# Feed-forward layers as seven products of quarter matrices in two phases, on one Trainium2 core

## The edit

Each of the two matrix products is cut into quarters and made by the seven products of Strassen's scheme (in Winograd's form, with shared sums) instead of eight. That needs sums of quarters of the weights, of the turned activations and of the products, with the high and low parts of each sum made anew. Up and down no longer alternate. In the first phase 16 chunks make the squared activations (as quarters 11, 21, 22, and the sums s1 to s4 in which quarter 12 appears), and all seven are stored to a new scratch in DRAM, 256 KB each. In the second phase the down product runs in four stages of eight turns: three stages with two products a turn and one with one. Each turn loads two chunks of one or two of the stored kinds and the matching quarters of the down weights, which are loaded seven quarters in all; the sums of weights are made in place. Products of several stages stay in PSUM, and between the stages VectorE gates them and adds them to x. x itself is stored to DRAM tile by tile during the output projection and loaded back in the second phase. The subtractions for the up weights move from GpSimd to VectorE. The loads for the mixer of layer 1 and for the second block are placed among or behind the last turns.

```diff
-SCRATCH_2 = {"hn": (1024, 1024), "sums": (1024 + 128, 1024)}
+SCRATCH_2 = {"hn": (1024, 1024), "sums": (1024 + 128, 1024), "hidden": (FFC, 7, P, 512)}
...
+def sp_keep_x(k, l, t):
+
+    k.sp.wait_ge(k.S.out_dve.at("x", l, t, 1))
+    k.nc.sync.dma_start(k.d["x_res"][at(t), :], k.outs.x[:, t, :]).then_inc(*x_stored(k, t).dma("kept", l))
+
+
 def sp_output(k, l):
     nc, S_, E, V, d = k.nc, k.S, k.sp, k.outs, k.d
     before_output(k, E, l)
-    sp_ff_start(k, l)
+    sp_up(k, l, 0)
     for t in range(1, NT):
         E.wait_ge(S_.out_pe.at("turn", l, t - 1, 1))
         nc.sync.dma_start(V.mixed, d["mixed"][at(t), :]).then_inc(*S_.mixed_in.dma(l, t))
+        if t >= 2:
+            sp_keep_x(k, l, t - 2)
+    sp_keep_x(k, l, NT - 2)
     E.wait_ge(S_.out_pe.at("out", l, NT - 1, 1))
-    sp_down(k, l, 0)
     sp_up(k, l, 1)
+    sp_keep_x(k, l, NT - 1)
 
 
...
         act_normed(k, l, t + 1)
         if t == 2:
-            act_up_high(k, l, 0)
+            act_up_high(k, l, 0, 1)
+    act_up_high(k, l, 0, 2)
+    act_up_high(k, l, 0, 5)
+    act_up_high(k, l, 0, 6)
     act_normed(k, l, NT - 1)
     act_normed_turned(k, l, NT - 2)
     act_normed_turned(k, l, NT - 1)
+    for p in (5, 6, 3, 7, 4):
+        act_right_high(k, l, p)
+        if p in (3, 7, 4):
+            act_up_high(k, l, 0, p)
 
...
+def dve_right_sums(k, l, tiles):
+
+    S_, E, v, h4 = k.S, k.dve, k.nc.vector, k.outs.h4
+    cols = slice(tiles[0] % 4 * P, (tiles[-1] % 4 + 1) * P)
+    b11, b12, b21, b22, t2 = h4[:, 0, 0, :, cols], h4[:, 0, 1, :, cols], h4[:, 1, 0, :, cols], h4[:, 1, 1, :, cols], k.ff.right[6][:, :, cols]
+    E.wait_ge(S_.out_dve.at("lo", l, tiles[-1] % 4 // 2), S_.out_dve.at("h0", l, tiles[-1]))
+    v.tensor_tensor(b11, b12, b11, ALU.subtract).then_inc(*S_.out_dve.up("t1", l, tiles[-1]))
+    E.wait_ge(S_.out_act.at("h1", l, tiles[-1]), S_.out_dve.at("t1", l, tiles[-1]))
+    v.tensor_tensor(t2, b22, b11, ALU.subtract).then_inc(*S_.out_dve.up("t2", l, tiles[-1]))
+    v.tensor_tensor(b12, b22, b12, ALU.subtract).then_inc(*S_.out_dve.up("t3", l, tiles[-1]))
+    E.wait_ge(S_.out_dve.at("t2", l, tiles[-1]))
+    v.tensor_tensor(b21, b21, t2, ALU.subtract).then_inc(*S_.out_dve.up("t4", l, tiles[-1]))
 
...
+            dve_first_low(k, l, t - 4)
+        if t == 5:
+            dve_right_sums(k, l, (4, 5))
+    k.dve.wait_ge(k.S.out_pe.at("high", l, NT - 1))
+    dve_up_sum(k, l, 0, 5)
+    dve_up_sum(k, l, 0, 6)
+    dve_up_low(k, l, 0, 2)
+    dve_up_low(k, l, 0, 5)
     dve_residual(k, l, NT - 1)
     dve_high_turned(k, l, NT - 2)
     dve_normed(k, l, NT - 1)
-    dve_low(k, l, NT - 2)
-    dve_normed_turned(k, l, NT - 1)
+    dve_right_sums(k, l, (6,))
+    dve_up_sum(k, l, 0, 3)
+    dve_up_sum(k, l, 0, 7)
+    dve_up_low(k, l, 0, 6)
+    dve_high_turned(k, l, NT - 1)
+    dve_right_sums(k, l, (7,))
+    for p in (5, 6, 3, 7, 4):
+        dve_right_low(k, l, p)
+        if p in (3, 7, 4):
+            dve_up_low(k, l, 0, p)
 
...
+
+
+
+LEFT_AT = {2: 26624, 5: 27648, 6: 28672, 3: 29696, 7: 30720, 4: 31744}
+RIGHT_LOW = {5: 8192, 7: 10240, 4: 12288, 3: 14336, 6: 32768}
+RIGHT_HIGH = {5: 16384, 6: 18432, 7: 20480, 4: 22528, 3: 24576}
+PASS = FFC // 2
+TURNS = 4 * PASS
...
+def sp_hidden(k, l, kind, n):
+
+    k.nc.sync.dma_start(k.d["hidden"][n, KINDS.index(kind)], hidden_place(k, kind, n)).then_inc(*hidden_stored(k, kind).dma(l, n))
+
+
+def sp_up_late(k, l, n):
+
+    S_, E = k.S, k.sp
+    E.wait_ge(S_.up_act.at("u21", l, n))
+    sp_hidden(k, l, "21", n)
+    E.wait_ge(S_.up_dve.at("s4", l, n))
+    sp_hidden(k, l, "s4", n)
+
+
+def sp_up_chunks(k, l):
+    S_, E = k.S, k.sp
+    for n in range(FFC):
+        if n > 0:
+            sp_up_late(k, l, n - 1)
+        if l + 1 < DEPTH:
+            sp_ada_unit(k, l + 1, n)
+        E.wait_ge(S_.up_act.at("u11", l, n))
+        sp_hidden(k, l, "11", n)
+        if n + 2 < FFC:
+            E.wait_ge(S_.up_dve.at("low", l, n, 4), S_.up_act.at("high", l, n, 4))
+            sp_up(k, l, n + 2)
+        if n == FFC - 1:
+            sp_down(k, l, 0)
+        E.wait_ge(S_.up_dve.at("s3", l, n))
+        sp_hidden(k, l, "s3", n)
+        E.wait_ge(S_.up_act.at("u22", l, n))
+        sp_hidden(k, l, "22", n)
+        E.wait_ge(S_.up_dve.at("s1", l, n))
+        sp_hidden(k, l, "s1", n)
+        E.wait_ge(S_.up_dve.at("s2", l, n))
+        sp_hidden(k, l, "s2", n)
+    sp_up_late(k, l, FFC - 1)
+
...
+def raw_slot(part, q):
+
+    return q % 3 if part < 2 else 3 if q == 0 else (q - 1) % 3
+
+
+def parts(q):
+
+    return (0, 1, 2, 3) if q < 3 * PASS else (0, 1)
+
...
+def sp_down_part(k, l, q, part):
+    S_, E, V = k.S, k.sp, k.ff
+    stage, s = q // PASS, q % PASS
+    what = LOADED[stage][part]
+    if part % 2 == 0:
+        src = k.d["hidden"][2 * s:2 * s + 2, KINDS.index(what)].rearrange("c p n -> p c n")
+        for n in (2 * s, 2 * s + 1):
+            E.wait_ge(hidden_stored(k, what).at(l, n))
+    else:
+        j, half = what
+        src = k.d["w_mlp_down"][l].rearrange("(c j p) n -> j p c n", j=2, p=P)[j][:, 2 * s:2 * s + 2, at(half, 512)]
+    if part == 1 and stage == 0:
+        E.wait_ge(S_.up_pe.at(l, FFC - 1, (1, 2, 4, 4)[s // 2]))
+        place = V.kept[s]
+    else:
+        raw_free(k, E, l, part, q)
+        place = V.raw[part][raw_slot(part, q)]
+    k.nc.sync.dma_start(place, src).then_inc(*down_arrived(k, part, q).dma(l, q))
+
+
+def sp_down(k, l, q):
+    for part in parts(q):
+        sp_down_part(k, l, q, part)
+
...
+def sp_back_x(k, l, t):
+
+    S_, E = k.S, k.sp
+    E.wait_ge(S_.down_pe.at(l, 0, 3), x_stored(k, t).at("kept", l))
+    if t >= 4:
+        for kind in KINDS:
+            E.wait_ge(hidden_stored(k, kind).at(l, FFC - 1))
+    k.nc.sync.dma_start(k.ff.x[:, t, :], k.d["x_res"][at(t), :]).then_inc(*x_stored(k, t).dma("back", l))
+
+
+def sp_store_x(k, l, t):
+    k.sp.wait_ge(k.S.down_dve.at("x", l, t))
+    k.nc.sync.dma_start(k.d["x_res"][at(t), :], k.ff.x[:, t, :]).then_inc(*x_stored(k, t).dma(l))
 
...
 def sp_ff(k, l):
     before_ff(k, E, l)
     if l + 1 < DEPTH:
         load_gains(k, l + 1, k.nc.sync)
...
+    sp_up_chunks(k, l)
+    for q in range(1, TURNS):
+        sp_down(k, l, q)
+        if q == 4:
+            for t in range(NT):
+                sp_back_x(k, l, t)
+        if l + 1 < DEPTH and q == 3 * PASS + 2:
+            sp_mixer_am(k, l + 1)
+        if l + 1 < DEPTH and q == 3 * PASS + 4:
+            sp_mixer_qk(k, l + 1)
+        if q == 3 * PASS + 3:
+            for t in range(NT // 2):
+                sp_store_x(k, l, t)
     if l + 1 < DEPTH:
...
+        sp_first_x(k, l + 1)
+        sp_mixer_o(k, l + 1)
+        sp_mixer_v(k, l + 1)
+        E.wait_ge(S_.down_pe.at(l, TURNS - 3, 3))
+        k.nc.sync.dma_start(k.mix.wkv_up, k.d["w_kv_up"][l + 1]).then_inc(*S_.kv_up_in.dma(l + 1))
+        E.wait_ge(S_.down_pe.at(l, TURNS - 1, 3))
+        sp_up_weights(k, l + 1)
     else:
         sp_second_ahead(k)
...
+def act_right_high(k, l, p):
+
     S_, E, V = k.S, k.act, k.ff
...
+    E.wait_ge(S_.out_pe.at("out", l, NT - 1, 1))
+    if p == 3:
+        E.wait_ge(S_.out_dve.at("h0", l, NT - 1), S_.out_act.at("h1", l, NT - 1))
+    else:
+        E.wait_ge(S_.out_dve.at({5: "t1", 6: "t2", 7: "t3", 4: "t4"}[p], l, NT - 1))
+    k.nc.scalar.activation(V.right_hi[p], V.right[p], ACT.Copy).then_inc(*S_.up_act.up("right", l, p))
+
+
...
+def act_up_sum(k, l, n, kind, place):
+
+    S_, E = k.S, k.act
+    E.wait_ge(S_.up_dve.at("c" + kind[1:], l, n))
+    k.nc.scalar.activation(place, place, ACT.Relu).then_inc(*E.up())
+    act_squared(k, l, n, kind, place)
+
+
...
+def act_down_copies(k, l, stage):
+
+    S_, E, V = k.S, k.act, k.ff
+    for i in range(4):
+        E.wait_ge(S_.down_pe.at(l, PASS * stage + PASS - 1, i))
+        if stage > 0:
+            E.wait_ge(S_.down_dve.at("both", l, stage - 1, i))
+        k.nc.scalar.activation(V.copied[i], k.ps[i], ACT.Copy).then_inc(*S_.down_act.up("copy", l, stage, i))
 
 
...
+def dve_up_sum(k, l, n, p):
+
     S_, E, V = k.S, k.dve, k.ff
-    v, w = k.nc.vector, V.down_w[down_slot(n)]
-    E.wait_ge(ff_arrived(k, down_slot(n)).at("down", l, n))
-    v.tensor_tensor(w, w, spread(k.gate[:, 1:2, :], P, 2, D), ALU.mult).then_inc(*S_.ff_dve.up("gated", l, n))
-    E.wait_ge(S_.ff_act.at("down_hi", l, n))
-    v.tensor_tensor(V.down_lo[down_slot(n)], w, down_high(k, n).bitcast(F32), ALU.subtract).then_inc(*S_.ff_dve.up("down_lo", l, n))
+    a11, a12, a21, a22 = (up_weight(k, n, j, i) for i in range(2) for j in range(2))
+    E.wait_ge(up_arrived(k, l, n))
+    if n > 0:
+        E.wait_ge(S_.up_pe.at(l, n - 1, p))
+    first, second, op = {5: (a21, a22, ALU.add), 6: (V.left[5], a11, ALU.subtract), 3: (a12, V.left[6], ALU.subtract), 7: (a11, a21, ALU.subtract)}[p]
+    if p in (6, 3):
+        E.wait_ge(S_.up_dve.at("sum", l, n, {6: 5, 3: 6}[p]))
+    k.nc.vector.tensor_tensor(V.left[p], first, second, op).then_inc(*S_.up_dve.up("sum", l, n, p))
+
...
+def dve_right_low(k, l, p):
```

(281 more changed lines are left out.)

382 lines of the change are left out of this document (163 added, 219 removed).

## What the kernel has to compute

```python
for l in range(DEPTH):                       # DEPTH = 2
    mod = (cond @ w_ada[l] + b_ada[l])[:, None, :]
    shift_a, scale_a, gate_a, shift_f, scale_f, gate_f = jnp.split(mod, N_MOD, axis=-1)
    ...
    x = x + gate_a * mix
    h = rms_norm(x) * (1.0 + scale_f) + shift_f
    x = x + gate_f * (jnp.square(jax.nn.relu(h @ w_mlp_up[l])) @ w_mlp_down[l])
```

## Where the time went without the edit

| | before |
|---|---|
| time, median of 3 runs | 3688.14 us (3681.18 to 3693.7) |
| span of the profiled execution | 3687.4 us |
| TensorE matmuls, busy | 3585.1 us, 97% |
| TensorE weight loads, busy | 2437.7 us, 66% |
| VectorE, busy | 1766.2 us, 48% |
| ScalarE, busy | 1072.0 us, 29% |
| GpSimd, busy | 627.5 us, 17% |
| DMA, mean | 364.79 MB, 99 GB/s |

### Profiler output for the unedited kernel

How to read it: one execution, slowest core, us unless ns; L and a number is a source line. 1 busy time by engine, 2 the same in 40 slices (tenths; PEclk the granted TensorE clock), 3 DMA queues, 4 the chain that set the end, 5 groups by cost and what they waited for, 6 DMA issues and landing times. The chain is left out here.

```text
span 3687.4 us, 43034 instructions
## 1 busy us (share of the span) xinstructions
PE 3585.1 (97%) x17499; PEld 2437.7 (66%) x17499; DVE 1766.2 (48%) x3240; ACT 1072.0 (29%) x1907; POOL 627.5 (17%) x639
## 2 busy tenths in 40 slices
PE   8999899999999999998999999999999997999998
PEld 4666558788888876665678888888884675333333
DVE  3666776455444446676854443333456654000002
ACT  2444333322222214443333222222150431111111
POOL 1121111111111101221111111111010001444443
PEclk9999999999999999999999999999999997999999
DMA  6001551222111140002611111111310124887643
GB/s 222 31 27 32 175 189 52 72 80 92 46 46 46 46 167 27 28 21 100 248 60 59 56 46 46 46 46 46 121 31 3 64 94 193 317 277 255 224 114 115
DMA packets 179058, 364.79 MB, mean 99 GB/s; under 512 B 38992, under 2 KB 108312, under 8 KB 172716
## 3 DMA queue, kind: packets, MB, share of 16 engines
q1 hardware_dynamic: 147484, 238.10, 18.8%
q0 software_dynamic: 29920, 123.28, 10.1%
q10 hardware_dynamic: 1456, 0.66, 0.1%
HBM read 521.86 MB, written 47.71 MB: 154 GB/s over the span
## 5 line engine op out<-in xcount | busy, mean ns | idle before, releaser
L226 PE MATMUL psum<-arena_r,arena_r 128*128 128x512 f32 (+1 forms) x4444 | 1389.7, 395 | 1.0 <-POOL weight_ring_r L2024 1.0
L226 PEld LDWEIGHTS psum<-arena_r,arena_r 128*128 128x128 f32 x4444 | 835.4, 189 | 200.4 <-issue 2.1
L226 PE MATMUL psum<-arena 128*128 128x128 f32 (+8 forms) x3834 | 767.4, 377 | 10.0 <-DVE arena L1229 3.8
L226 PEld LDWEIGHTS psum<-arena 128*128 128x128 f32 (+1 forms) x3834 | 470.6, 193 | 263.7 <-issue 195.9
L226 PE MATMUL psum<-arena_r,weight_ring_r 128*128 128x512 f32 (+1 forms) x1616 | 553.8, 388 | 1.3 <-DVE arena_r L2462 1.3
L2067 DVE TENSOR_TENSOR arena<-arena,psum 128x512 f32<-128x512 f32 x512 | 342.9, 685 | 247.8 <-PE psum L226 247.8
L226 PE MATMUL psum<-weight_ring_r,arena_r 128*128 128x512 f32 x1126 | 452.4, 402 | 0.0
L3888 PE MATMUL psum<-arena 128*64 128x512 f32 x1536 | 342.4, 598 | 6.2 <-DMA arena<-in_expert_w_gate,be_i 5.4
L2024 POOL TENSOR_TENSOR weight_ring_r<-weight_ring,arena_r 128x1024 fp32r<-128x1024 f32 x64 | 154.9, 2422 | 1115.5 <-ACT arena_r L1974 1115.5
L226 PEld LDWEIGHTS psum<-arena_r,weight_ring_r 128*128 128x128 f32 x1616 | 299.8, 188 | 66.3 <-DVE arena_r L2462 1.6
L2058 DVE TENSOR_TENSOR arena_r<-arena,arena_r 128x512 fp32r<-128x512 f32 x128 | 88.6, 692 | 471.1 <-ACT arena_r L2012 471.1
(11 more groups left out here) (432 smaller groups left out, 3401.2 us busy)
## 6 DMA issues: line engine op xcount, KB each, us to landing
arena<-in_w_ada SPq DMA_DIRECT2D x36, 1024.0 KB, 7.6
weight_ring<-in_w_mlp_up SPq DMA_DIRECT2D x32, 1024.0 KB, 5.4
weight_ring<-in_w_mlp_down SPq DMA_DIRECT2D x32, 1024.0 KB, 5.0
arena<-in_w_in SPq DMA_DIRECT2D x6, 2048.0 KB, 19.1
arena<-in_w_out SPq DMA_DIRECT2D x4, 2048.0 KB, 10.3
arena<-tmp_mixed SPq DMA_DIRECT2D x16, 512.0 KB, 3.3
arena<-in_w_ada SPq DMA_DIRECT2D x16, 512.0 KB
tmp_x_res<-arena SPq DMA_DIRECT2D x16, 512.0 KB, 2.7
```

The lines of the kernel that those rows point to most:

```text
L226: i = self.nc.tensor.matmul(out, lhs, rhs, start=start and n == 0, stop=stop and n == len(pairs) - 1)
```

## Measured

The kernel now needs 1.6% less time.

The kernel after takes 3629.37 us (median of 4 runs, 3622.95 to 3634.78) against 3688.19 us before: 0.9842 of it, 95% interval 0.9825 to 0.9860, or 58.8 us less. The profiled execution spans 3633.5 us.

The account below looks back on a forecast made before the run. The prediction took TensorE to bound the kernel: 178 us saved less 10, 36, 30 and 10 us left 92 us, in round terms 3595 us; as some seams may overlap it said 3590 us, range 3535 to 3660.

Parts of the forecast that it names:

- One matmul in eight, 178 us: Both feed-forward layers: 384 of 3072 matmuls a layer go, 768 x 0.231 = 178 us off TensorE, which sets the time.
- VectorE's work fits beside the shorter TensorE, with 10 us lost in layer 0: First phase: VectorE's 13.1 us a chunk, 16.4 in layer 0, fits in TensorE's 19.4; 10 us for late sums.
- 18 us a layer at the start, from right-hand sums that queue on VectorE: Layer start: five right-hand sums need high and low parts before the first chunk runs through, 18 us a layer.
- 15 us a layer between the phases, between the stages and at the end: Stores and loads between phases, gating of banks between stages, and crowded loads in the last turns: 15 us a layer.
- the 10 us put down: Next mixer and second block, whose weights come later: 10 us lost.
- The rival: loads of the second phase at 143 GB/s, 3768 us: Second phase: 62.9 MB a layer takes 440 us where TensorE needs 311, about 3768 us; slower given 0.10.
- the sum had 92: Whole kernel: 178 - 10 - 36 - 30 - 10 = 92 us gained, in round terms 3595 us.

## Looking back

### Why the prediction was right in its direction and range, and too hopeful by 39 us

The main cause of the small gain is a load asked for too late. The change saves 768 matmuls, worth about 178 us, and 58.8 us arrived. 73 us of the missing 119 us went to the modulation weights in layer 0: with only their load issued a chunk earlier the kernel takes 3555.15 us (0.9645 of before) instead of 3629.37 us (0.9842).

- **One matmul in eight, 178 us.** Right. The trace has exactly 768 matmuls fewer (by the distance of their starts, 0.2333 us instead of 0.231, they are worth 179 us), TensorE had been idle for only 1.1 and 0.5 us in these layers before, and in layer 1, which has no modulation beside it, 69.8 us of the 89 us for one layer arrived.
- **VectorE's work fits beside the shorter TensorE, with 10 us lost in layer 0.** This is the step that failed, as a size: the loss was 73 us. The sum of work was right (a chunk has the 19 operations on VectorE and the 17 on ScalarE), and doubling a unit's work on top of the earlier load cost 26.7 us. What the step left out is where the work stands. The store of the last sum of a chunk is issued ahead of the load for the modulation unit, and that sum is made by VectorE just before the unit. So the load cannot be issued until VectorE is about to need it. VectorE stood waiting for it 16 times, 71.8 us in all; the next sums of weights stood behind it, and TensorE waited 41.3 us in 14 places. The clock took about 33 us more: it was granted at 0.92 there and at 1.00 with the load in time. With the late load kept and the unit moved behind those sums the kernel took 3588.97 us, 40 us less than the change as it was, which shows that the place in the queue, and not the load alone, made much of the price. The kernel before waited for these weights too, 12.2 us in 10 places, but TensorE was idle for only 1.1 us in that layer, so little that it needed stood behind them.
- **18 us a layer at the start, from right-hand sums that queue on VectorE.** The mechanism was right for two of three waits and the size a little low: TensorE is idle 15 to 16 us a layer there, of which 4.5 us are for the norm of the last tile, which the step did not have, and the matmuls behind the waits run slowly (12 took 4.8 us instead of 2.9), some 7 us a layer. Taking the first sum ahead gave 3.6 us in all, within the uncertainty: the wait moved on to later products, some 5 us shorter in layer 1 and no shorter in layer 0, where a modulation unit stands next in the queue. Moving two low parts to GpSimd made the last wait longer by 3.8 us in each layer, by as much as VectorE's queue ended later.
- **15 us a layer between the phases, between the stages and at the end.** About 10 us of waits in layer 1 and 15 us in layer 0 after the change as it was, read from the trace and not tried by itself; in layer 0 the lower clock behind them (0.97 over 325 us) costs up to 10 us more. The loads of the next mixer and the second block cost some 5 us of the 10 us put down.
- **The rival: loads of the second phase at 143 GB/s, 3768 us.** It fell. That phase moved 226 and 215 GB/s, and TensorE was busy 314 of 325 us and 306 of 315 us.

That the miss is no larger than 39 us is partly luck, because a second error went the other way. With the load in time 131 us arrived, where the sum had 92. What the sum lacked is that the remaining matmuls came closer together, worth about 30 us (below). Put together for that run: 178 us and these 30 us, less 54 us of added idle time in the two layers (32 us at the two starts, 17.5 us waiting for the second phase's low parts, the rest in short waits) and less 17 us for 34 us of work at the lower clock, is 137 us; the two layers came out 135 us shorter, and the rest of the kernel 4 us longer. These terms are read from the trace; only the 73 us are shown by a run of their own.

### What to carry to other kernels

When a change makes the busiest engine's work shorter, look for whatever the other queues wait for, and not only at the sum of their work: an engine that takes work in order, as VectorE does here, passes a late load on to everything behind it. Issue a load before the stores whose data are made just ahead of its use, or put the work that waits behind the work that the busiest engine needs. An idle GpSimd is not free help for VectorE: look at VectorE's durations while GpSimd runs.

### What the runs showed of the hardware

- The clock added some 0.8 us to each microsecond of waiting: 33 us beside 41 us in layer 0. In its first phase TensorE waited about 3 us a chunk (41.3 us in 14), and the 12 matmuls behind a wait took about 4.55 us where they take 2.91 us otherwise; the granted clock was 0.92, a mean of its two levels, 2.4 and 1.2 GHz. In the run with the modulation unit moved behind the sums, with waits of 1.44 us, the clock was 0.99 and they took 3.02 us. The same wait need not cost the same twice: after one of 3.37 us in the second phase the next 360 matmuls took 84.51 us in layer 0 and 81.89 us in layer 1 of the change as it was. The Trainium skill ("TensorE: Matmul & The Clock Gate", What's actually happening) says that a gate sets the clock by how busy TensorE has been; the trace agrees.
- A VectorE operation with two inputs from SBUF and a GpSimd operation with two inputs from SBUF did not overlap: while two operations of GpSimd took 9.98 us, operations of VectorE took 4.51 us instead of 0.69 and 6.68 us instead of 2.28, and the second of them ended 2.1 us after GpSimd did, close to the 2.28 us that it takes alone. A VectorE sum with one input in PSUM was not slowed (0.68 us). The Trainium skill ("SBUF — State Buffer", Who interferes with whom) says that a VectorE instruction with two SBUF inputs contends with a GpSimd instruction that reads SBUF; the trace agrees.
- Matmuls of the same shape follow each other at slightly different distances: 0.2333 us in the kernel before (fifteen in 3.50 us, from 2200.38 to 2203.88), 0.2284 us in the first phase after (1204 in the 275 us from 2025 to 2300) and 0.2271 us in the second (768 in 174.45 us). What makes the difference stays open; over both phases of both layers it is worth about 30 us (2688 matmuls of each phase), an estimate from these distances.
